# Three low parts on GpSimd at the experts' entry, and the order of experts ahead of the largest count

## The edit

It has four pieces. GpSimd makes the low parts of halves 1 to 3 (`POOL_LO`), with a semaphore of their own, `pool_lo_done`, for which the users of these halves wait; VectorE counts half 4 as four. On VectorE the operations of the experts' order stand ahead of those of `most_i`. The first arrangement of places moves into `gathered_experts`, behind the first gathered low part, and the wait for it behind half 5. TensorE runs four unread products instead of six behind the sums of places.

```diff
@@ -44,6 +44,7 @@
 STEPS = E * S_MOE
 HALF = 1024
 AHEAD = 6
+POOL_LO = (1, 2, 3)
 SMALL = (1, 3, 5, 7)
 HEAD = 2
 LEAD = 2
@@ -438,6 +439,7 @@
         g_row_loaded = sem("g_row_loaded")
         half_hi_done = sem("half_hi_done")
         half_lo_done = sem("half_lo_done")
+        pool_lo_done = sem("pool_lo_done")
         half_used = sem("half_used")
         sil_done = sem("sil_done")
         prod_done = sem("prod_done")
@@ -633,7 +635,10 @@
 
         def wait_half_lo(eng, m):
 
-            eng.wait_ge(half_lo_done, m + 1)
+            if m in POOL_LO:
+                eng.wait_ge(pool_lo_done, POOL_LO.index(m) + 1)
+            else:
+                eng.wait_ge(half_lo_done, m + 1)
 
         def few_steps(i):
 
@@ -653,7 +658,7 @@
             eng.wait_ge(half_hi_done, r + 1)
             eng.tensor_tensor(half_lo[:, r % AHEAD, :], raw_of(m // 2)[:, HALF * (m % 2):HALF * (m % 2) + HALF],
                               half_hi[:, r % AHEAD, :].bitcast(F32), ALU.subtract)\
-                .then_inc(half_lo_done, halves)
+                .then_inc(pool_lo_done if m in POOL_LO else half_lo_done, halves)
 
         def drams(key):
 
@@ -789,6 +794,9 @@
             for l in range(L):
                 pool.affine_select(out=ws[:, l, :, :], in_=ws[:, l, :, :], compare_op=ALU.is_ge, fill=0.0, base=0,
                                    pattern=[[0, 4], [-1, P]], channel_multiplier=1).then_inc(ws_lower, 1)
+
+            for m in POOL_LO:
+                split_half_lo(pool, m, m)
 
             def fetch_rows(e):
 
@@ -1094,7 +1102,7 @@
             pe.matmul(spot[:, 0:E], tri, chosen[:, 0, now], start=True, stop=True)
             pe.matmul(spot[:, E:2 * E], tri, chosen[:, 1, now], start=True, stop=False)
             signals(pe.matmul(spot[:, E:2 * E], ones[:, :], chosen[:, 0, now], start=False, stop=True), ready, "places")
-            keep_busy(6)
+            keep_busy(4)
 
             few_y = (bank[5], bank[7])
 
@@ -2127,14 +2135,8 @@
             step(tt(place[:, :, now], spots, others, ALU.add))
             choose(0)
             step(tt(cnt, tie, counts[:, 0:E], ALU.add))
-            dve.tensor_reduce(most[:, :], counts[:, 0:E], AX, ALU.max)
             step(tt(more, down(cnt), across(cnt), ALU.is_gt))
             step(dve.tensor_reduce(order, more, AX, ALU.add))
-            step(ts(last_small, order, len(SMALL) - 1.0, None, ALU.is_equal))
-            step(tt(last_small, last_small, counts[:, 0:E], ALU.mult))
-            step(dve.tensor_reduce(third[:, :], last_small, AX, ALU.add))
-            ts(most_i[:, :], third[:, :], CAP / FEW, most[:, 0:1], ALU.mult, ALU.max).then_inc(most_ready, 1)
-
             def weights():
 
                 dve.wait_ge(ed_ready, 1)
@@ -2166,8 +2168,11 @@
             dve.tensor_reduce(perm, more, AX, ALU.add).then_inc(order_ready, 1)
             dve.wait_ge(order_ready, 3)
             dve.tensor_copy(perm_i[:, :], perm).then_inc(perm_ready, 1)
-            arrange(0, place, place_p)
-            dve.wait_ge(sent, 2)
+            dve.tensor_reduce(most[:, :], counts[:, 0:E], AX, ALU.max)
+            step(ts(last_small, order, len(SMALL) - 1.0, None, ALU.is_equal))
+            step(tt(last_small, last_small, counts[:, 0:E], ALU.mult))
+            step(dve.tensor_reduce(third[:, :], last_small, AX, ALU.add))
+            ts(most_i[:, :], third[:, :], CAP / FEW, most[:, 0:1], ALU.mult, ALU.max).then_inc(most_ready, 1)
             dve.wait_ge(most_ready, 1)
 
             def next_lo(u):
@@ -2212,10 +2217,11 @@
 
             def gathered_experts():
                 gathered_lo(0, 0, 5)
-                split_half_lo(dve, 1, 1)
+                arrange(0, place, place_p)
                 gathered_lo(0, 1, 7)
-                for m in range(2, AHEAD):
-                    split_half_lo(dve, m, m)
+                for m in range(4, AHEAD):
+                    split_half_lo(dve, m, m, 1 if m > 4 else 1 + len(POOL_LO))
+                dve.wait_ge(sent, 2)
                 choose(1)
                 dve.memset(h_few[:, :, FEW:P], 0.0).then_inc(h_few_zero, 1)
                 weights()
@@ -2265,8 +2271,10 @@
                     ks = slice(2 * j, 2 * j + 2)
                     tt(h_lo[:, ks, :], bank[j][:, :].rearrange("p (k n) -> p k n", k=2), h_hi[:, ks, :].bitcast(F32), ALU.subtract)\
                         .then_inc(all_lo, 1)
-                for m in range(1, AHEAD):
-                    split_half_lo(dve, m, m)
+                for m in range(4, AHEAD):
+                    split_half_lo(dve, m, m, 1 if m > 4 else 1 + len(POOL_LO))
+                arrange(0, place, place_p)
+                dve.wait_ge(sent, 2)
                 weights()
                 arrange(1, gate, gate_p)
                 dve.tensor_copy(slot_token[:, :], token[:, 0:1].to_broadcast([P, E])).then_inc(sent, 1)
```

## The program it belongs to

```python
def moe_ffn(h, router, w1, w3, w2):
    logits = (t @ router).astype(jnp.float32)
    top_v, top_i = lax.top_k(logits, TOP_K)
    top_w = jax.nn.softmax(top_v, axis=-1)
    gates = jnp.sum(jax.nn.one_hot(top_i, N_EXPERTS, dtype=jnp.float32) * top_w[..., None], axis=1)
    ...
    for e in range(N_EXPERTS):
        out = out + gates[:, e:e + 1] * swiglu(t, w1[e], w3[e], w2[e])
```

## The kernel as it stood

| what | value |
|---|---|
| time, median of 3 runs | 1502.58 us (1502.07 to 1504.14) |
| profiled execution, its own time | 1503.12 us |
| its span in the trace | 1501.4 us |
| PE busy | 1452.4 us, 97% |
| DVE busy | 1262.9 us, 84% |
| ACT busy | 1096.6 us, 73% |
| POOL busy | 94.6 us, 6% |
| mean granted TensorE clock | 0.993 of full speed |

### One profiled run, no edit

The page is one execution under the profiler, slowest core; times in us unless marked ns, Lnnn a source line. Parts: engine busy times, 40 slices in busy tenths (PEclk is TensorE's granted clock), DMA queues, the critical chain, the costliest instruction groups (busy, mean ns, idle before and its releaser), DMA issues.

```text
span 1501.4 us, 22229 instructions
## 1 busy us (share of the span) xinstructions
PE 1452.4 (97%) x8407; PEld 1259.6 (84%) x8407; DVE 1262.9 (84%) x1408; ACT 1096.6 (73%) x1306; POOL 94.6 (6%) x48
## 2 busy tenths in 40 slices
PE   7999989999999999999999999999999999999996
PEld 7999969999899998888877877787877887778884
DVE  5887775454588867799999999999999999999996
ACT  5685553333457663678888888888898889898885
POOL 4000000000000000000000031000040000040001
PEclk9999999999999999999999999999999999999998
DMA  9545336555444443999999999999999999999993
GB/s 278 200 148 193 141 142 222 177 188 193 144 169 173 177 158 132 408 359 421 409 421 409 409 405 416 420 421 405 412 413 423 420 409 408 421 416 421 421 421 117
DMA packets 66439, 467.02 MB, mean 311 GB/s; under 512 B 7658, under 2 KB 7894, under 8 KB 11030
## 3 DMA queue, kind: packets, MB, share of 16 engines
q1 hardware_dynamic: 63878, 458.27, 76.2%
q0 software_dynamic: 2400, 7.24, 2.4%
q10 hardware_dynamic: 48, 0.02, 0.0%
HBM read 460.26 MB, written 5.24 MB: 310 GB/s over the span
## 4 chain that ended last, share of the span: by engine, by line
PE 71%; DVE 19%; ACT 6%; issue 2%; DMA 1%; POOL 0%; DVEq 0%; SPq 0%; ACTq 0%
DVE w_lo L654 13%; PE bank L844 9%; PE bank L845 9%; PE bank L846 9%; PE bank L1154 9%; PE bank L1158 9%; PE bank L1155 9%; PE bank L1110 4%; PE bank L1107 4%; PE bank L1119 1%; ACT w_hi L582 1%; DMA ring<-in_w_in 1%; PE bank L1223 1%; ACT w_hi L648 1%; DVE w_lo L590 1%
## 5 line engine op out<-in xcount | busy, mean ns | idle before, releaser
L654 DVE TENSOR_TENSOR w_lo<-arena,w_hi 128x1024 fp32r<-128x1024 f32 x528 | 617.6, 1216 | 28.4 <-ACT w_hi L648 24.4
L648 ACT ACTIVATE w_hi<-arena 128x1024 fp32r<-128x1024 f32 x528 | 533.7, 1053 | 60.2 <-PE bank L1158 56.7
L590 DVE TENSOR_TENSOR w_lo<-ring,w_hi 128x2048 fp32r<-128x2048 f32 x94 | 214.9, 2289 | 128.2 <-ACT w_hi L582 127.1
L844 PE MATMUL bank<-h_hi,w_hi 128*128 128x256 f32 x992 | 283.2, 285 | 1.8 <-DVE h_lo L1748 1.7
L845 PE MATMUL bank<-h_lo,w_hi 128*128 128x256 f32 x992 | 280.6, 283 | 0.0
L846 PE MATMUL bank<-h_hi,w_lo 128*128 128x256 f32 x992 | 280.6, 283 | 0.0
L582 ACT ACTIVATE w_hi<-ring 128x2048 fp32r<-128x2048 f32 x94 | 179.7, 1913 | 105.5 <-PE bank L846 80.0
L844 PEld LDWEIGHTS bank<-h_hi,w_hi 128*128 128x128 f32 x992 | 190.2, 192 | 4.0 <-issue 2.9
L845 PEld LDWEIGHTS bank<-h_lo,w_hi 128*128 128x128 f32 x992 | 190.3, 192 | 0.5
L846 PEld LDWEIGHTS bank<-h_hi,w_lo 128*128 128x128 f32 x992 | 190.2, 192 | 0.0
L1154 PE MATMUL bank<-w_hi,h_hi 128*128 128x512 f32 x448 | 177.3, 396 | 0.0
(11 more groups left out here) (308 smaller groups left out, 2189.9 us busy)
## 6 DMA issues: line engine op xcount, KB each, us to landing
arena<-in_moe_w SPq DMA_DIRECT2D x270, 1024.0 KB, 10.7
ring<-in_moe_w SPq DMA_DIRECT2D x66, 1024.0 KB, 10.7
ring<-in_ffn_w SPq DMA_DIRECT2D x33, 1024.0 KB, 4.8
ring<-in_w_gate SPq DMA_DIRECT2D x32, 1024.0 KB, 4.8
ring<-in_w_in SPq DMA_DIRECT2D x15, 1024.0 KB, 6.4
ring<-in_w_branch SPq DMA_DIRECT2D x8, 1024.0 KB, 4.7
ring<-in_w_out SPq DMA_DIRECT2D x8, 1024.0 KB, 4.8
x_tok<-in_x SPq DMA_DIRECT2D x2, 512.0 KB, 4.2
```

The lines of the kernel that those rows point to most:

```text
L590: nc.vector.tensor_tensor(w_lo[:, m % LO, :], raw, w_hi[:, m % HI, :].bitcast(F32), ALU.subtract)\
L648: nc.scalar.activation(half_hi[:, r % AHEAD, :], raw_of(n)[:, HALF * (m % 2):HALF * (m % 2) + HALF], ACT.Copy)\
L654: eng.tensor_tensor(half_lo[:, r % AHEAD, :], raw_of(m // 2)[:, HALF * (m % 2):HALF * (m % 2) + HALF], half_hi[:, r % AHEAD, :].bitcast(F3 ...
L844: pe.matmul(out_, a[0], b[0], start=start, stop=False)
```

## Measured

The kernel needs nearly the same time, 0.35% more.

The changed kernel takes 1507.41 us (median of 8 runs, 1505.65 to 1509.2) where the kernel before, in the same series, takes 1502.16 (8 runs, 1499.83 to 1504.14): a ratio of 1.0035, 95% interval 1.0024 to 1.0046, which is 3.6 to 6.9 us slower. The prediction was 1507.4 us. The profiled execution took 1509.2 us, with a span of 1507.5.

A forecast was written before the change was run, and what follows sets the result against it. TensorE was taken to bound the steady part, and VectorE's chain of small operations the routing. 4.86 + 0.31 - 0.33 = +4.84 us gave 1507.96 us for the profiled execution, 1507.4 on the median's scale, range 1501.8 to 1511.0.

The forecast's parts named there:

- exclusion at three named comparisons: In routing, GpSimd's SBUF reads and VectorE's two-SBUF-tensor operations exclude each other; three operations wait, delaying `chosen` 4.86 us.
- the thread: Routing's chain of small VectorE operations, about 0.2 us each, from the logits to `chosen`, each waiting for the one before.
- The likeliest case: Exclusion in the routing with turns of 1.35 us or more, taken as 1.96; 1507.4 us; chance 0.62, long turns included.
- no exclusion: Rival for the routing: GpSimd and VectorE don't shut each other out; -0.02 us, time 1502.6 us; chance 0.19.
- short turns: Rival for the routing: exclusion exists, but each GpSimd low part holds only 0.98 us; +1.90, 1504.5 us; chance 0.14.
- The turn: Time one GpSimd low part shuts VectorE out in the routing: 1.96 us, between bounds of 0.98 and 3.2.
- One-tensor operations pass: In the routing, VectorE operations with one SBUF tensor are not held up by GpSimd operations that read SBUF.
- The order of experts: Ahead of the largest count on VectorE: `most_i` 0.93 us later, ScalarE's first gathered high part +0.31 us.
- Four idle products, cost 0: Behind the sums of places: clock returns 2.9 us after they begin, so cost 0; up to 3.9 if it doesn't.
- The relief: At the experts' entry, VectorE loses three low parts, 3.4 us; only TensorE's gap at half 6 goes, -0.33 us.
- the ring: In the experts' steady part, waits close on TensorE, so any head start of VectorE or a load is used up.

The follow-up runs named there:

- e2: Kernel before plus only the three GpSimd low parts, old order and six idle products kept; 1507.05 us, ratio 1.0028.
- e4: Changed kernel with each of GpSimd's three low parts made in four pieces of 256 columns; 1507.05 us, ratio 1.0032.
- e5: Changed kernel with one low part (half 1) on GpSimd instead of three, VectorE making four; 1503.42 us, ratio 1.000.
- e7: Changed kernel with all five low parts on VectorE, GpSimd copying raw weights into their slots instead; 1507.2 us, ratio 1.0039.
- e8: Changed kernel with 22 idle products instead of 8 in front of the sums of places; 1507.79 us, ratio 1.0043.
- e6: Changed kernel with all five low parts on VectorE, GpSimd only filling their slots with zeros; 1504.26 us, ratio 1.001.
- e10: Kernel before with four idle products instead of six behind the sums of places, nothing else; 1502.91 us, ratio 0.9998.
- e3: Changed kernel with GpSimd waiting for the experts' order (perm_ready) before its three low parts; 1502.32 us, ratio 0.9997.
- e9: Changed kernel with GpSimd's low parts waiting for the experts' permutation, and six idle products instead of four; 1502.94 us, ratio 1.000.
- e1: Changed kernel with all five low parts back on VectorE, the other three pieces staying; 1504.72 us, ratio 1.001.

## Looking back

### Why the prediction was right

**The mechanism and the size.** The step that carried the forecast, exclusion at three named comparisons, holds in every kernel with GpSimd's reading in the thread (after, e2, e4, e5, e7, e8), and fails to appear only where GpSimd works later or only writes. The likeliest case was the right one; "no exclusion" and "short turns" fell with the durations of 1.85 to 2.07 us. The turn was put at 1.96 us from columns times tensors. From the end of VectorE's operation in front to GpSimd's own end it is 2.26, 2.28 and 2.26 us (616.81 to 619.07, 619.10 to 621.38, 621.41 to 623.67), 0.3 more. Against that, the prediction gave each waiting comparison its full 0.17 us behind GpSimd's end, and it ends 0.03 behind. Three turns of 2.26 and three times 0.03, less the 1.53 us from the end of the scaling to the end of the third comparison in the kernel before (615.66 to 617.19), are 5.34, beside the 5.37 measured; 4.86 was 0.5 short. As foreseen, a recorded duration holds waiting: the first low part's 2.91 us begin 0.65 us before the scaling ends.

The Trainium skill's figure ("GPSIMD Engine Reference", section 3.1), halved to an estimate of 2.25 us, is what these records show; the 5.7 us that the prediction worked out from it were too many because of the 0.17 us that it added behind each turn. The Trainium skill's rule ("SBUF — State Buffer", section "Who interferes with whom") names reading on GpSimd and two SBUF inputs on VectorE, and says that a GpSimd instruction which only writes does not contend with these; e6 (0.17 us) and e7 (1.60 us) agree with both halves.

**"One-tensor operations pass" was too wide.** True of the reductions (0.17 us at 619.13), it is not true of `TENSOR_SCALAR`: 0.78 us behind pieces (e4) and 0.34 behind fills (e6), for 0.17. The same section of the Trainium skill lists that operation among those that can take the shared ports. It changed nothing here, because GpSimd was done before the first one.

**The order of experts.** `most_i` was to come 0.93 us later behind `chosen`. It starts 630.48 - 624.36 = 6.12 us behind it, 0.85 more than before. But this did not reach TensorE. ScalarE's read of it, put at 0.89 us, took 0.46:

```profile
L1691 ACTq TENSOR_LOAD <-most_i x1: 464/464/464, 630.7 to 630.7; - x1
```

By the prediction's steps with this read ScalarE was free at 630.69 + 0.06 + 0.46 + 0.14 = 631.35, and its first gathered high part, which was to follow from the read, waited for the gather until 632.26 (`PE bank L1196` in its bracket). So this step, put at +0.31 us, cost nothing in itself; what was added behind `chosen` came from the next one. What shortens the read isn't shown: it took 0.46 or 0.47 us in after, e2, e4 and e8, and 0.89 to 1.09 in the other nine profiles.

**Four idle products, cost 0: the step that failed.** Its price came from the clock returning 2.9 us after these products began. It took 5.3 us: they began at 626.74, and the clock is still 0.50 at 631.5:

```profile
621.50:622.00 0.50, 0.00 (x0) 0.00 (x0) 0.43 (x3) 0.00 (x0) 0.50 (x1) 0.83 1.10 459
...
631.50:632.00 0.50, 0.50 (x4) 0.50 (x4) 0.00 (x0) 0.00 (x0) 0.00 (x0) 0.50 0.24 57
632.00:632.50 0.50, 0.50 (x6) 0.50 (x5) 0.00 (x0) 0.23 (x1) 0.00 (x0) 0.93 0.89 213
```

So two thirds of the gather ran at 1.2 GHz (5.42 us against 3.87), its first half came 632.26 - 631.35 = 0.91 us after ScalarE was free, and TensorE went from its last product straight to the first of the experts. What was added behind `chosen` can be read off TensorE alone: from `chosen` to the gather 4.24 us instead of 5.09, two unread products fewer (-0.85), and from the gather to the first expert product 5.17 us instead of 3.71 (+1.46), together +0.61. It is not the number of products that did it: e10 with four gathers in 4.26 us, e2 with six behind the same delay in 4.23, e3 with four in 3.81 and e9 with six in 4.27. One row's delay was taken for a constant.

**The relief.** Predicted -0.33 us, the gap before half 6. The gap is gone in the changed kernel, and the gain is larger. From the first expert product to the nineteenth high part that ScalarE makes from `arena` it is 655.05 - 626.65 = 28.40 us in before and 661.34 - 633.77 = 27.57 in after:

```profile
655.05 1.06 ACT L648 ACTIVATE w_hi<-arena 128x1024 fp32r<-128x1024 f32 x1 [2.20 <-PE bank L1158]
```

```profile
661.34 1.06 ACT L653 ACTIVATE w_hi<-arena 128x1024 fp32r<-128x1024 f32 x1 [2.10 <-PE bank L1166]
```

That is -0.83 us, and 140 us further on it is still -0.80: it neither grows nor is given back, so the ring does close on TensorE as read. The size was misread because a gap in the timeline of pipelined products is not what was lost. In the kernel before, the same product of halves 6 and 7 starts at

```profile
635.64 0.39 PE L1155 MATMUL bank<-w_hi,h_lo 128*128 128x512 f32 x1
...
637.62 0.39 PE L1155 MATMUL bank<-w_hi,h_lo 128*128 128x512 f32 x1
```

1.98 us apart, where a half takes 1.36: 0.62 us were lost behind a gap shown as 0.33. The other 0.2 us are small differences between there and the nineteenth high part.

**The sum.** Measured: +5.36 (thread) + 0.61 (behind `chosen`) - 0.83 (relief) = +5.14, beside a difference of the medians of 5.25. Predicted: 4.86 + 0.31 - 0.33 = +4.84. Three terms were each too small in size, by 0.5, 0.3 and 0.5 us, and the last worked against the other two; the near agreement of the total is luckier than the steps. That the time itself came out at 1507.41 for 1507.4 is luck once more: the kernel before had a median of 1502.16 us beside the changed one, 0.42 below the 1502.58 from which the forecast was added up, and this hid that 4.84 was 0.41 short of 5.25.

### What to carry to other kernels

Work given to GpSimd is not free because GpSimd is idle: look at what VectorE does in the same microseconds, and if that is a chain of short operations on two SBUF tensors, each can wait for a whole GpSimd operation that reads SBUF. Put such work where VectorE's operations are long and nobody waits for them; the three low parts cost 5 us ahead of `chosen` and nothing that the runs can tell behind `perm_i` (0.9997, interval 0.9987 to 1.0007). And read a lost time off the spacing of the products, not off the gap shown before one.

### What was not expected of the hardware

- TensorE's clock fell to the lower level though TensorE was never shown idle: in e8 it was busy in every microsecond from 603 to 624, from 613.67 with the router's products of 128x8 and from 617.16 with the 22 unread ones of 128x512, and the clock was 0.50 from 618. It returned in the microsecond from 621, and fell again at 628, behind waits of 1.43 us for `chosen` and 0.62 for the selection.
- The lower level lasted from about 3.4 us (e3, 619.0 to 622.4) to 10.2 us (after, 621.8 to 632.0) with nearly the same products around it, and moved the stretch by a microsecond and more between kernels that differ by two unread products (14.60 us in e3, 16.19 in e9).
- Unread products can themselves be waited for: at the lower clock the eight in front of the sums ended behind `chosen`, and the sums began 1.1 us behind it in e1 and e9 instead of 0.23.
- GpSimd subtractions of 128x256 follow one another every 0.69 us, those of 128x1024 every 2.30 us: in four pieces the same work took a fifth longer.
